# The first layer's beginning reordered: GpSimd's copies, the modulation units, the first weight split

## The chip, the core and the metric

The kernel runs on one core of a Trainium2 chip. The metric is the device time of one execution in microseconds (us), as the median of several executions. Before the change it was 1766.61 us, from three executions of 1766.3, 1766.61 and 1771.61 us.

## What is computed

The reference chains two transformer blocks over 256 tokens of width 1024, all in fp32, with two layers each. The change lies at the very beginning of the first block's first layer:

```python
c_act = silu(c)                                   # one vector of 1024
mod = c_act @ w_ada + b_ada                       # 1024 x 6144 weights, six vectors of 1024
sh1, sc1, g1, sh2, sc2, g2 = split(mod, 6)
h = rmsnorm(x, norm1_w) * (1 + sc1) + sh1
u = h @ w_in                                      # 1024 x 5632 weights
...                                               # pooling, short convolution, q/k norm, rope, attention
x = x + g1 * (merged @ w_out)
h2 = rmsnorm(x, norm2_w) * (1 + sc2) + sh2
x = x + g2 * ((silu(h2 @ w_gate) * (h2 @ w_up)) @ w_down)
```

The second block (three kinds of attention and a mixture of 16 experts) follows it and is not touched.

## The kernel before, in words

**Engines and queues.** Each engine has its own instruction list, written out by hand, and semaphores tie them together. SP issues nearly all loads of weights, in one fixed order. GpSimd (POOL) issues small parameter copies. TensorE (PE) multiplies, ScalarE (ACT) makes the high halves, VectorE (DVE) the low halves and everything elementwise.

**Products in three terms.** A weight unit is 1 MB (128 partitions x 2048 fp32). It lands in one of three slots of `raw`; ACT copies it, rounded to the matmul type, to `whi` (`split` on ACT, its instruction on line 843); DVE computes `wlo` = raw - whi (`split` on DVE, line 1330), and only that frees the slot of `raw` for SP's next load. PE then does 24 matmuls of 128x512 for a unit (`product`, line 2212). The activations are treated alike: `ft` -> `xt_hi` by ACT (`high`, line 854) and `xt_lo` by DVE (`low`, line 1410).

**The modulation sums.** A vector of `mod` is the sum of four units of `w_ada`, 1 MB each. `early_ada(n)` on DVE multiplies the two rows of unit n by entries of `cact` and adds them into `acc` (lines 1313 and 1315). Units 0 to 3 make the first vector (the shift), units 4 to 7 the second (the scale), unit 8 begins the third. Below they are called sum units 0 to 8. Units 0 to 2 land in `raw`, units 3 to 8 in `raw_deep`, whose six slots are the same memory as `whi[0..2]` and `wlo[0..2]`. When a vector's four units are in, DVE raises `acc_done`, PE sums over the partitions (`sum_mod`, line 2191) and DVE adds the bias (`take_mod`, line 1352).

**What SP issues, in order:** the identity, `c`, sum unit 0, `x` (1 MB), sum units 1 to 7, weight units 0 and 1 of `w_in` (each when the sum unit in its slot of `raw` has been read), sum unit 8, five small constants, weight unit 2, weight unit 3 (when DVE's `split(0)` has freed its slot), weight unit 4 (when `split(1)` has), and so on around the ring.

**What GpSimd issues:** after four tiny copies of positions and two memsets, lines 764 to 772, at once and in a row: for both layers the q and k norm rows (`qkw`, 4 copies that spread a row over 128 partitions) and the pooling weights (`poolw`, 8 copies), then the two rows of `grow` (a row of 4 KB to each of 128 partitions, 512 KB a copy). `qkw` is first needed in step 7 of DVE's product loop, `grow` in step 9, `poolw` later still, by PE.

**DVE's order in the first layer** (from line 1575): `cact`, sum unit 0, the parameter columns, `mean_square` of both row tiles, `rsqrt` of both tiles (each five small instructions, lines 1365 to 1369, that wait for a square root of ACT), sum units 1 to 7, `take_mod(0)`, `take_mod(1)`, `norm_columns`, then

```python
normed(0); normed(1)          # ft, of banks 0 and 1
low_bank(0); split(0); low_bank(1)
normed(2); normed(3); low_bank(2); low_bank(3)
split(1); early_ada(2 * ADA)  # sum unit 8
dve.wait_ge(params_in, PARAMS)
```

(one instruction per line in the source), and then the loop over steps s, which begins with `split(s + 2)`; in step 0 the rope angles follow it, in step 3 the rope tables, in steps 5 to 8 the norm and rope of q and k.

**ACT's order** (from line 883): two squares, then root and `scale_rows` of tile 0, root and `scale_rows` of tile 1, a wait until both vectors are summed on DVE (`acc_done` 2), `split(0)`, four `high`, `split(1)`, and then the loop, which begins with `split(2)`.

**PE's order:** it turns the scaled rows (line 2245), sums vector 0, sums vector 1, and begins `product(0)` when banks 0 and 1 have their low halves, `product(1)` when banks 2 and 3 have.

Of the kernel before, what the change touches and what calls it, by code (L numbers as in the profile page):

```python
# [37 lines left out]
NT = T // P  # L38
# [3 lines left out]
RAW = 3  # L42
# [27 lines left out]
ADA = 4  # L70
# [177 lines left out]
def program(nc, A, out):  # L248
    with ExitStack() as top:
# [20 lines left out]
        xt_hi = sb("xt_hi", [P, KD, T], F32R, ctx=turned)  # L270
# [481 lines left out]
        @block.gpsimd  # L752
        def _(pool):
            for i, name in enumerate(("positions", "positions_2")):
                for t in range(NT):
                    pool.dma_start(posi[:, i, t:t + 1],
                                   A[name][0, P * t:P * (t + 1)].rearrange("(p a) -> p a", a=1)).then_inc(positions_in, 16)
            pool.memset(ones[:, :], 1.0).then_inc(zeroed, 1)
            pool.memset(poolw[:, :, :, :], 0.0).then_inc(zeroed, 1)

            pool.wait_ge(zeroed, 2)
            for l in range(LAYERS):
                for i, name in enumerate(("q_norm_w", "k_norm_w")):
                    pool.dma_start(qkw[:, l, i, :], A[name][l].partition_broadcast(P)).then_inc(params_in, 16)
                for g in range(4):
                    h = 64 * (g % 2)
                    pool.dma_start(poolw[h:h + 64, l, g // 2, h:h + 64], A["pool_w"][l, g, :, :]).then_inc(params_in, 16)
            for l in range(LAYERS):

                pool.wait_ge(*x_final.at(l, 0))  # L770
                for i, vec in enumerate((2, 5)):
                    pool.dma_start(grow[:, i, :],
                                   A["b_ada"][l, D * vec:D * (vec + 1)].partition_broadcast(P)).then_inc(grow_in.sem, 16)

            def norm_rows(gain, bias):
                pool.dma_start(lnw[:, 0, :], gain.partition_broadcast(P)).then_inc(lnw_in.sem, 16)
                pool.dma_start(lnw[:, 1, :], bias.partition_broadcast(P)).then_inc(lnw_in.sem, 16)

            pool.wait_ge(*acc_read.at(LAYERS - 1, 6))
            norm_rows(A["ln_in_g_2"], A["ln_in_b_2"])  # L780
            pool.wait_ge(*x_final.at(LAYERS, 0))

            pool.memset(rw[:, :, :], 0.0).then_inc(rw_zero, 1)
            pool.dma_start(mask2[:, :], A["c_mask2"]).then_inc(params2_in, 16)
            pool.dma_start(tri[:, :], A["c_tri"]).then_inc(params2_in, 16)
            pool.dma_start(slots[:, :], A["c_slot"]).then_inc(params2_in, 16)
            for l in range(LAYERS):
                for dst, src in ((cg[:, l, 0:CQ], A["mla_q_norm_g_2"]), (cg[:, l, CQ:CQ + CKV], A["mla_kv_norm_g_2"]),
                                 (lamr[:, l, 0, :], A["diff_lam_q1_2"]), (lamr[:, l, 1, :], A["diff_lam_q2_2"]),
                                 (lamr[:, l, 2, :], A["diff_lam_k1_2"]), (lamr[:, l, 3, :], A["diff_lam_k2_2"]),  # L790
                                 (subg[:, l, :], A["diff_subln_g_2"]), (fbias[:, l, :], A["fox_f_bias_2"])):
                    pool.dma_start(dst, src[l].partition_broadcast(P)).then_inc(params2_in, 16)
            pool.wait_ge(rw_zero, 1)
            for k in range(KD // 2):
                pool.dma_start(rw[:, 2 * k:2 * k + 2, 0:NE],
                               A["router_w_2"][2 * P * k:2 * P * (k + 1), :].rearrange("(p j) n -> p j n", j=2)).then_inc(params2_in, 16)
            pool.dma_start(fold[:, :], A["c_fold"]).then_inc(params2_in, 16)
            pool.dma_start(rbias[:, :], A["router_bias_2"].partition_broadcast(P)).then_inc(params2_in, 16)
            for l in range(LAYERS):

                pool.wait_ge(*h_ready.at2(l, 0))

                pool.sem_inc(rows_free, 1)
                norm_rows(A["ln1_g_2"][l], A["ln1_b_2"][l])
                for s in (S2_OUT, S2_OUT + 1):
                    _, units, cols = weights2(s, l)
                    part, _, read, _ = ring2(s)

                    pool.wait_ge(*hi_done.at2(l, s + 1))
                    pool.tensor_tensor(slot(wlo, s % SPLIT, units, cols), parts_of(part, units, cols),  # L810
                                       slot(whi, s % SPLIT, units, cols).bitcast(F32), ALU.subtract).then_inc(read.sem, 1)
                pool.wait_ge(*h_ready.at2(l, 2))
                pool.sem_inc(rows_free, 1)
                norm_rows(A["ln2_g_2"][l], A["ln2_b_2"][l])
# [6 lines left out]
        def _(act):  # L821
# [13 lines left out]
            for l in range(LAYERS):  # L835
# [47 lines left out]
                if l == 0:  # L883
                    for t in range(NT):
                        square(t)
                    for t in range(NT):
                        root(NORM1 + t, t, t + 1)
                        scale_rows(NORM1, t)
                    act.wait_ge(*acc_done.at(0, 2))
                    split(0)  # L890
                    for b in range(4):
                        high(X_NORM1 + b, xt_hi[:, 2 * b:2 * b + 2, :])
                    split(1)
                else:

                    act.wait_ge(*x_final.at(l - 1, 5))
                    square(0)
                    root(NORM1, 0, 1)
                    scale_rows(NORM1, 0)
                    act.wait_ge(*x_final.at(l, 0))  # L900
                    square(1)
                    high_tile(X_NORM1, 0, 0)
                    root(NORM1 + 1, 1, 2)
                    split(1)
                    high_tile(X_NORM1 + 1, 0, 1)
                    scale_rows(NORM1, 1)
                    for h in range(2):
                        high_tile(X_NORM1 + 2 + h, 1, h)
# [304 lines left out]
        def _(dve):  # L1213
# [46 lines left out]
            for l in range(LAYERS):  # L1260
# [312 lines left out]
                if l == 0:  # L1573
                    dve.wait_ge(csig_ready, 1)
                    lk(dve.tensor_tensor(cact[:, :], mp[:, 2, 0:KD], csig[:, :], ALU.mult))
                    early_ada(0)
                    dve.wait_ge(params_t, LAYERS)
                    for i in range(LAYERS):
                        dve.tensor_copy(pcol[:, i, :], mp[:, i, 0:PC_ROWS]).then_inc(params_ready, 1)
                    dve.wait_ge(params_ready, LAYERS)  # L1580
                    for t in range(NT):
                        mean_square(0, t)
                    for t in range(NT):
                        rsqrt(NORM1 + t, t, t + 1)
                    for n in range(1, 2 * ADA):
                        early_ada(n)
                    take_mod(0)
                    take_mod(1)
                    norm_columns(0, 0)

                    def normed(b):
                        f = X_NORM1 + b
                        bank_done(f)
                        for k in range(2):
                            c = 2 * b + k
                            ins = dve.tensor_scalar(ft[:, f % 2, T * k:T * (k + 1)], mp[:, b, T * k:T * (k + 1)],
                                                    scol[:, 0, c:c + 1], modc[:, 0, c:c + 1], ALU.mult, ALU.add)
                            if k == 0:
                                lk(ins)
                        ins.then_inc(ft_ready.sem, 1)  # L1600

                    def low_bank(b):
                        low(X_NORM1 + b, xt_hi[:, 2 * b:2 * b + 2, :], xt_lo[:, 2 * b:2 * b + 2, :])

                    normed(0)
                    normed(1)
                    low_bank(0)
                    split(0)
                    low_bank(1)
                    normed(2)  # L1610
                    normed(3)
                    low_bank(2)
                    low_bank(3)
                    split(1)
                    early_ada(2 * ADA)
                    dve.wait_ge(params_in, PARAMS)
                else:
                    norm_tail(X_NORM1, 0, 0, NORM1, 0, lambda: split(1))
                qkcur, poolcur = qkw[:, l, :, :], poolw[:, l, :, :]
                for s in range(10):  # L1620
# [4 lines left out]
                        angles()  # L1625
                    if l == 0 and s == 3:
                        rope()
                    if 5 <= s < 9:
                        qk_norm_rope(s - 5)
                    if s == 9:  # L1630
# [1145 lines left out]
```

## Time and profile before

| what | before |
|---|---|
| median of three executions | 1766.61 us (1766.3 to 1771.61) |
| profiled execution, span from first to last instruction | 1763.0 us |
| PE busy | 1579.6 us, 90% of the span |
| DVE busy | 938.6 us, 53% |
| ACT busy | 619.9 us, 35% |
| bytes moved | 427.65 MB, mean 243 GB/s |

The profile is of one execution; its own time is not listed apart from its span, which is 3.6 us below the median of the three (what lies around the span is the start and the end of the program). Two matters are read from it here: the first 90 us in order of time, where the change lies, and the DMA queues in that stretch (q1 carries SP's loads, q0 GpSimd's copies, q10 ACT's). A row of the timeline gives the start, the duration, engine and line, output <- inputs, the shape and the count, and in brackets how long the engine sat idle before it and what ended that.

### The profile page before, as it was taken

What the parts mean: (1) busy time and instruction counts of PE and PEld (TensorE: products, weight loads), DVE (VectorE), ACT (ScalarE), POOL (GpSimd) and SP (SyncE); (2) the same over time, 40 slices, a digit from 0 to 9 for tenths busy, and PEclk for the clock granted to TensorE, in tenths of its full rate; (3) what the DMA queues carried; (4) which work ended last, traced back from release to release, by engine and by line L of the source; (5) the groups of instructions that cost most, each with busy time, mean ns of one, the idle gap of its engine ahead of it and who ended that gap; (6) DMA issues with size and microseconds to landing.
All of it is one profiled execution on the core that took longest, in us unless ns stands there. A gap on an engine that the chain in (4) does not pass through costs nothing.

```text
span 1763.0 us, 18871 instructions
## 1 busy us (share of the span) xinstructions
PE 1579.6 (90%) x7463; PEld 1084.8 (62%) x7463; DVE 938.6 (53%) x1410; ACT 619.9 (35%) x883; POOL 49.4 (3%) x66
## 2 busy tenths in 40 slices
PE   2889999999798999999979996999986996999995
PEld 2777877888676787788868773333335875433331
DVE  5897577874578657764566765111006786211102
ACT  2443534433344454443434642111113572111111
POOL 2000000000000000000030200000000010000000
PEclk8899999999899999999989897999998998899997
DMA  9686445975567534565555335999995417599994
GB/s 344 209 281 213 142 162 174 316 246 212 180 227 272 194 120 167 203 212 183 211 135 188 109 120 213 410 409 409 409 359 177 137 49 283 223 409 409 409 409 170
DMA packets 149963, 427.65 MB, mean 243 GB/s; under 512 B 8104, under 2 KB 16544, under 8 KB 149872
## 3 DMA queue, kind: packets, MB, share of 16 engines
q1 hardware_dynamic: 146192, 417.43, 64.4%
q0 software_dynamic: 3456, 8.87, 1.8%
q8 instruction: 64, 1.05, 0.2%
q14 instruction: 27, 0.22, 0.0%
q10 hardware_dynamic: 224, 0.07, 0.0%
HBM read 425.30 MB, written 1.05 MB: 242 GB/s over the span
## 4 chain that ended last, share of the span: by engine, by line
PE 61%; DVE 19%; SPq 7%; DMA 6%; ACT 4%; issue 3%; DVEq 0%; ACTq 0%
PE gp L2212 26%; PE gp L2615 9%; PE gp L2426 8%; SPq L735 6%; DVE wlo L1330 4%; PE gp L2634 4%; PE mp L2655 2%; DVE acc L1240 2%; DMA raw_more<-in_exp_w_up 2%; PE gp L2600 2%; DMA raw<-in_w_in 2%; ACT whi L843 2%; DMA raw_deep<-in_w_ada 1%; PE mp L2483 1%; PE mp L2482 1%
## 5 line engine op out<-in xcount | busy, mean ns | idle before, releaser
L1330 DVE TENSOR_TENSOR wlo<-raw,whi 128x2048 fp32r<-128x2048 f32 (+1 forms) x132 | 289.2, 2194 | 201.4 <-ACT whi L843 199.5
L843 ACT ACTIVATE whi<-raw 128x2048 fp32r<-128x2048 f32 (+1 forms) x132 | 241.7, 1835 | 309.4 <-PE gp L2212 157.9
L2212 PE MATMUL gp<-whi,xt_hi 128*128 128x512 f32 (+1 forms) x800 | 318.3, 398 | 21.7 <-DVE xt_lo L1391 8.4
L2212 PE MATMUL gp<-wlo,xt_hi 128*128 128x512 f32 (+1 forms) x800 | 310.4, 388 | 0.0
L2212 PE MATMUL gp<-whi,xt_lo 128*128 128x512 f32 (+1 forms) x800 | 310.4, 388 | 0.0
L2212 PEld LDWEIGHTS gp<-whi,xt_hi 128*128 128x128 f32 x800 | 154.0, 192 | 64.0 <-issue 13.1
L2212 PEld LDWEIGHTS gp<-whi,xt_lo 128*128 128x128 f32 x800 | 153.7, 192 | 31.0
L2212 PEld LDWEIGHTS gp<-wlo,xt_hi 128*128 128x128 f32 x800 | 154.2, 193 | 29.2 <-issue 1.0
L2079 DVE TENSOR_SCALAR pr<-slots,key,dg 128x128 f32<-128x128 f32 x64 | 19.3, 344 | 262.2 <-PE gp L2645 262.2
L2426 PE MATMUL gp<-whi,xt_hi 128*128 128x512 f32 (+1 forms) x224 | 86.2, 385 | 5.9 <-DVE xt_lo L1780 3.1
L1240 DVE SCALAR_TENSOR_TENSOR acc<-raw,cact,acc 128x1024 f32<-128x1024 f32 x69 | 88.4, 1282 | 1.9 <-DMA raw<-in_w_ada 0.5
L2093 DVE TENSOR_TENSOR pr<-pr,gp 64x512 f32<-64x512 f32 x32 | 21.7, 679 | 123.2 <-ACT pr L1160 123.2
L2426 PE MATMUL gp<-wlo,xt_hi 128*128 128x512 f32 (+1 forms) x224 | 84.8, 378 | 0.0
L2426 PE MATMUL gp<-whi,xt_lo 128*128 128x512 f32 (+1 forms) x224 | 84.6, 378 | 0.0
L1154 ACT ACTIVATE cgc<-gp 128x256 f32<-128x256 f32 x32 | 12.3, 384 | 187.3 <-PE gp L2645 187.3
L1257 DVE TENSOR_TENSOR wlo<-raw,whi 128x2048 fp32r<-128x2048 f32 (+3 forms) x32 | 59.5, 1859 | 33.9 <-ACT whi L1025 32.6
L2212 PE MATMUL gp<-whi,at_hi 128*128 128x512 f32 x176 | 70.5, 401 | 1.3 <-DVE at_lo L1428 1.3
L2212 PE MATMUL gp<-wlo,at_hi 128*128 128x512 f32 x176 | 69.6, 395 | 0.0
L2212 PE MATMUL gp<-whi,at_lo 128*128 128x512 f32 x176 | 69.5, 395 | 0.0
L2634 PE MATMUL gp<-raw_deep,pr 128*64 128x512 f32 x288 | 65.4, 596 | 1.5 <-ACT pr L1155 1.5
L1025 ACT ACTIVATE whi<-raw 128x2048 fp32r<-128x2048 f32 (+3 forms) x36 | 57.5, 1601 | 25.1 <-PE gp L2426 13.5
L2655 PE MATMUL mp<-pr,cgc 64*128 64x512 f32 x256 | 63.6, 615 | 2.8 <-ACT pr L1165 2.8
(402 smaller groups left out, 2359.9 us busy)
## 6 DMA issues: line engine op xcount, KB each, us to landing
raw<-in_w_in SPq DMA_DIRECT2D x60, 1024.0 KB, 5.9
raw<-in_w_ada SPq DMA_DIRECT2D x42, 1024.0 KB, 5.5
raw_deep<-in_exp_w_down SPq DMA_DIRECT2D x36, 1024.0 KB, 16.9
raw_deep<-in_exp_w_gate SPq DMA_DIRECT2D x30, 1024.0 KB, 14.6
raw_deep<-in_exp_w_up SPq DMA_DIRECT2D x30, 1024.0 KB, 16.7
raw<-in_w_gate SPq DMA_DIRECT2D x20, 1024.0 KB, 5.1
raw<-in_w_up SPq DMA_DIRECT2D x20, 1024.0 KB, 5.2
raw<-in_w_down SPq DMA_DIRECT2D x20, 1024.0 KB, 5.0
```

What stands on the lines that cost most here:

```text
L735: sp.dma_start(parts_of(part, units, cols), src).then_inc(there.sem, 16)
L843: act.activation(slot(whi, s % SPLIT, units, cols), slot(raw, g % RAW, units, cols), ACT.Copy).then_inc(hi_done.sem, 1)
L1025: act.activation(slot(whi, s % SPLIT, units, cols), parts_of(part, units, cols), ACT.Copy).then_inc(hi_done.sem, 1)
L1240: ins = dve.scalar_tensor_tensor(out=a, in0=w[:, k, :], scalar=c, in1=a, op0=ALU.mult, op1=ALU.add)
L1257: dve.tensor_tensor(slot(wlo, s % SPLIT, units, cols), parts_of(part, units, cols), slot(whi, s % SPLIT, units, cols).bitcast(F32), ALU.su ...
L1330: dve.tensor_tensor(slot(wlo, s % SPLIT, units, cols), slot(raw, g % RAW, units, cols), slot(whi, s % SPLIT, units, cols).bitcast(F32), AL ...
L2212: mm = pe.matmul(gp[:, q % 2, t, 0:wide], a[:, chunk, ts], w[:, unit, c0:c0 + wide], start=first and n == 0 and m == 0, stop=last and n == ...
L2426: mm = pe.matmul(gp[:, q % 2, t, 0:cols], a[:, chunk0 + unit, ts], w[:, unit, :], start=first and unit == 0 and m == 0, stop=last and unit ...
L2600: mm = pe.matmul(bank, h[:, t, P * c:P * (c + 1)], pick[:, t, :], start=t == 0 and h is h_hi, stop=t == 1 and h is h_lo)
L2615: mm = pe.matmul(bank[columns, :], a[:, chunk0 + c, column0:column0 + CAP], w[:, c, :], start=first and c == 0, stop=last and c == 3)
L2634: mm = pe.matmul(bank_y[CAP * n:CAP * (n + 1), :], ag[:, CAP * chunk:CAP * (chunk + 1)], w[:, c, COLS * n:COLS * (n + 1)], start=chunk == ...
L2655: mm = pe.matmul(mp[:, 2 * t + half, :], back[rows, P * t:P * (t + 1)], yx[rows, :], start=e == 0, stop=e == NE - 1)
```

## The change

There are four edits, all of the first layer alone. GpSimd waits for `acc_done` 2 before its 14 copies of `qkw`, `poolw` and `grow`. DVE does sum unit 1 ahead of `mean_square` and sum unit 2 ahead of `rsqrt`. DVE's `split(0)` moves from behind `low_bank(0)` to between `take_mod(0)` and `take_mod(1)`, and its wait for the parameter copies moves from ahead of the loop to step 5. ACT does both roots and then both `scale_rows`; its `split(0)` waits for the reading of sum unit 3 (whose slot of `raw_deep` is `whi[0]`) instead of `acc_done` 2, and its `split(1)`, behind a wait for the reading of sum unit 4, moves ahead of the last two `high`.

```diff
             pool.memset(poolw[:, :, :, :], 0.0).then_inc(zeroed, 1)
 
             pool.wait_ge(zeroed, 2)
+
+            pool.wait_ge(*acc_done.at(0, 2))
             for l in range(LAYERS):
                 for i, name in enumerate(("q_norm_w", "k_norm_w")):
                     pool.dma_start(qkw[:, l, i, :], A[name][l].partition_broadcast(P)).then_inc(params_in, 16)
@@ ACT
                     for t in range(NT):
                         root(NORM1 + t, t, t + 1)
+                    for t in range(NT):
                         scale_rows(NORM1, t)
-                    act.wait_ge(*acc_done.at(0, 2))
+
+                    act.wait_ge(early_read, RAW + 1)
                     split(0)
-                    for b in range(4):
+                    for b in range(2):
                         high(X_NORM1 + b, xt_hi[:, 2 * b:2 * b + 2, :])
+                    act.wait_ge(early_read, RAW + 2)
                     split(1)
+                    for b in range(2, 4):
+                        high(X_NORM1 + b, xt_hi[:, 2 * b:2 * b + 2, :])
@@ DVE
                     dve.wait_ge(params_ready, LAYERS)
+                    early_ada(1)
                     for t in range(NT):
                         mean_square(0, t)
+                    early_ada(2)
                     for t in range(NT):
                         rsqrt(NORM1 + t, t, t + 1)
-                    for n in range(1, 2 * ADA):
+                    for n in range(3, 2 * ADA):
                         early_ada(n)
                     take_mod(0)
+                    split(0)
                     take_mod(1)
                     norm_columns(0, 0)
@@ DVE
                     low_bank(0)
-                    split(0)
                     low_bank(1)
@@ DVE
                     split(1)
                     early_ada(2 * ADA)
-                    dve.wait_ge(params_in, PARAMS)
@@ DVE, in the loop over s
+                    if l == 0 and s == 5:
+                        dve.wait_ge(params_in, PARAMS)
                     if 5 <= s < 9:
                         qk_norm_rope(s - 5)
```

## Rows read from the trace of the kernel before

**Rows 1.** The page: its first line.
```profile
span 1763.0 us, 18871 instructions
```

**Rows 2.** Stretches of 4 us: time, busy us (instructions) of PE, PEld, DVE, ACT, POOL; PEclk; DMA share; GB/s.
```profile
12.00:16.00 4.00, 0.50 (x2) 0.29 (x2) 0.68 (x4) 3.55 (x6) 0.00 (x0) 1.00 1.02 265
...
36.00:40.00 4.00, 0.12 (x1) 0.12 (x1) 3.78 (x4) 0.14 (x1) 0.00 (x0) 0.50 1.05 395
...
44.00:48.00 4.00, 0.00 (x0) 0.00 (x0) 3.93 (x6) 1.26 (x2) 0.00 (x0) 0.50 0.31 115
```

**Rows 3.** The chain that ended last, in order of time: start, duration, what.
```profile
65.84 2.21 DVE wlo L1330
68.07 5.07 DMA raw<-in_w_in
```

**Rows 4.** Timeline of DVE, ACT and PE, 13 to 60 us.
```profile
13.18 0.37 DVE L1579 COPY pcol<-mp 128x72 f32<-128x72 f32 x2 [3.16 <-PE mp L2177]
...
18.40 0.16 DVE L1365 RECIPROCAL rr<-rs 128x1 f32<-128x1 f32 x1 [1.31 <-ACT rs L864]
...
19.17 0.16 DVE L1369 TENSOR_TENSOR rr<-rr,rt 128x1 f32<-128x1 f32 x1
...
23.36 2.60 DVE L1315 SCALAR_TENSOR_TENSOR acc<-raw,cact,acc 128x1024 f32<-128x1024 f32 x2 [1.51 <-DMA raw<-in_w_ada]
26.68 2.60 DVE L1315 SCALAR_TENSOR_TENSOR acc<-raw_deep,cact,acc 128x1024 f32<-128x1024 f32 x2 [0.73 <-DMA raw_deep<-in_w_ada]
...
31.88 7.89 DVE L1315 SCALAR_TENSOR_TENSOR acc<-raw_deep,cact,acc 128x1024 f32<-128x1024 f32 x6 [0.29 <-DMA raw_deep<-in_w_ada]
...
39.86 1.91 ACT L843 ACTIVATE whi<-raw 128x2048 fp32r<-128x2048 f32 x1 [19.34 <-DVEq L1323]
...
43.49 0.17 DVE L1352 TENSOR_TENSOR modc<-gp,pcol 128x8 f32<-128x8 f32 x1 [3.41 <-PE gp L2191]
...
43.89 2.21 DVE L1596 TENSOR_SCALAR ft<-mp,scol,modc 128x256 f32<-128x256 f32 x4
...
46.61 2.28 DVE L1330 TENSOR_TENSOR wlo<-raw,whi 128x2048 fp32r<-128x2048 f32 x1
48.81 0.68 DVE L1410 TENSOR_TENSOR xt_lo<-ft,xt_hi 128x512 fp32r<-128x512 f32 x1
...
49.60 0.76 PE L2212 MATMUL gp<-whi,xt_hi 128*128 128x512 f32 x1 [6.14 <-DVE xt_lo L1410]
...
54.06 2.29 DVE L1330 TENSOR_TENSOR wlo<-raw,whi 128x2048 fp32r<-128x2048 f32 x1 [1.11 <-ACT whi L843]
56.27 0.75 DVE L1313 TENSOR_SCALAR acc<-raw_deep,cact 128x1024 f32<-128x1024 f32 x1
...
58.37 2.29 DVE L1330 TENSOR_TENSOR wlo<-raw,whi 128x2048 fp32r<-128x2048 f32 x1
```

**Rows 5.** Issues at 2.58, 13.70, 20.42 and 37.77 us: output<-input, queue, count, KB, us to landing.
```profile
raw<-in_w_ada SPq DMA_DIRECT2D x1, 1024.0 KB, 16.5
...
raw_deep<-in_w_ada SPq DMA_DIRECT2D x1, 1024.0 KB, 23.2
...
raw<-in_w_in SPq DMA_DIRECT2D x1, 1024.0 KB, 19.2
...
raw<-in_w_in SPq DMA_DIRECT2D x1, 1024.0 KB, 11.9
```

**Rows 6.** Timeline of POOL, 4 to 12 us: its first and its last copies here.
```profile
4.50 0.54 POOL L764 DMA_DIRECT2D qkw<-in_q_norm_w  x1 [0.29 <-POOL poolw L759]
...
10.87 1.11 POOL L772 DMA_DIRECT2D grow<-in_b_ada  x2
```

**Rows 7.** DMA queues from 4 to 26 us: packets, MB, share of 16 engines.
```profile
q1 hardware_dynamic: 1671, 6.48, 78.1%
q0 software_dynamic: 783, 1.31, 21.3%
```

**Rows 8.** The grow copies, issued 10.87 to 11.98 us: as in rows 5, median to landing.
```profile
grow<-in_b_ada POOLq DMA_DIRECT2D x2, 512.0 KB, 11.8
```

## The prediction

> **What bounds the kernel now.** The page comes first. Its span is 1763.0 us [rows 1], 3.6 us under the median of 1766.61 us; the sum below is a difference of two spans and is taken from the median as it stands. The change touches only the first 60 us, so the windows come next [rows 2]: the DMA engines' share is full from 4 to 44 us (1.02 and 1.05 in two of these stretches) and then falls to 0.31, while PE does little before 48 us. This is a stage of loads and DVE. In it one stretch stands out: 12 to 16 us moved 265 GB/s at full share, 36 to 40 us 395.
>
> The chain of waits says who carries what is won there. Behind the change it runs through DVE's `split(3)` at 65.84 and from there into a load of `w_in` at 68.07 that needed the slot freed [rows 3]. So what counts is how early DVE ends `split(2)` and the work behind it, not how early PE starts. The place to read the gain is `split(2)`, which began at 58.37 [rows 4].
>
> The timeline gives the order ahead of that [rows 4]. Sum unit 2 began when it landed (23.36, after 1.51 idle), unit 3 too (26.68, 0.73 idle), unit 5 (31.88, 0.29 idle): DVE follows the loads closely. Both sums were in at 31.88 + 7.89 = 39.77. `take_mod(1)` began 3.72 later (43.49, 3.41 of it idle, waiting for PE's sum), and PE's first product at 49.60, with `split(0)` in between (46.61 to 48.81, 2.20). Then DVE lost 1.11 waiting for ACT's half of `split(1)`, began it at 54.06, sum unit 8 at 56.27 and `split(2)` at 58.37.
>
> **The change, part by part.**
>
> *GpSimd's copies.* In before they are issued from 4.50 to 11.98 us [rows 6]. From 4 to 26 us their queue moved 1.31 MB and its packets took 21.3% of 22 us, 4.7 us of every DMA engine [rows 7]. At the price that the big loads pay in the same rows (78.1% of 22 us for 6.48 MB, 2.65 us per MB) the bytes alone would be 3.5 us. Unit 1 was issued at 2.56 and landed 16.5 us later, at 19.06; unit 7, issued at 13.69, at 36.89; weight unit 0, issued at 20.41, at 39.61; weight unit 2, issued at 37.76, at 49.66 [rows 5]. With the queue's own time off, all that lands after 23 us lands 4.7 earlier; I take this rather than 3.5, since the engines were at full share at only 265 GB/s, so the small packets cost more than their bytes. The Trainium skill (DMA: Bandwidth & Descriptors, "Anatomy of one DMA") gives the moving part as bytes over 436 GB/s, an estimate of 3.0 us here; by it the sum would be 1761.2, and the row of the queue speaks for more.
>
> *Units 1 and 2 moved ahead.* They cost nothing of themselves (2.60 each, as before), but without them the earlier landings would be lost behind the norm. The norm's small instructions are 0.19 apart (18.40 to 19.17 over four [rows 4]), so `mean_square` takes 0.4 and the two `rsqrt` 1.9. These 1.9 now lie in DVE's path, behind unit 2. Their roots on ACT are ready by then. Unit 2 lands at 23.36 - 4.7 = 18.7 and ends at 21.3, if unit 1 has landed by 15.7, 3.4 of its 16.5 us earlier. Then 1.9 for `rsqrt` (23.2), 2.60 for unit 3 (25.8), 2.10 for unit 4 (a vector's first unit, as unit 8 shows: 58.37 - 56.27), 7.9 for units 5 to 7: 35.8. Unit 7 lands at 32.2, so DVE no longer waits. Gain: 39.8 - 35.8 = **4.0**.
>
> *Split(0) into the wait for the second sum.* Weight unit 0 lands at 39.61 - 4.7 = 34.9, ACT's half takes 1.91 (36.8), DVE's 2.28 (39.1). `take_mod(1)` can begin at 35.8 + 3.72 = 39.5. So it is hidden with 0.4 to spare, and **2.2** leave the path between `take_mod(1)` and PE. `low_bank(1)` then waits about 0.15 for ACT's `high`. PE starts at 39.5 + 6.11 - 2.20 + 0.15 = 43.6.
>
> *Split(1) ahead of ACT's last two `high`.* It is done before DVE wants it: the **1.1** goes. `high(2)` ends 1.91 later for it, but DVE is in `normed(3)` then. Weight unit 1 comes a unit after weight unit 0, near 37.5, in time.
>
> *The wait for the parameters* moves to step 5, past 75 us. The copies begin at 35.8 now, their last issue at 35.8 + 7.5 = 43.3, and grow took 11.8 us to land [rows 8]: 55. Nothing waits. Behind GpSimd's new wait stand only these copies.
>
> *What the moved copies hit.* They come among weight unit 1, sum unit 8, the constants and weight unit 2. The first three have slack (unit 8 is wanted at 49). Weight unit 2 would land at 49.66 - 4.7 = 45.0; with the copies' 4.7 put back ahead of it, at 49.7, as before. ACT's half then ends at 51.65. DVE without waiting would begin `split(2)` at 58.37 - 4.0 - 2.2 - 1.1 + 0.15 = 51.2. Cost: **0.45**. That is the late thing next. The bounds: nothing, if weight unit 2 passes ahead of the copies; and at most both grow copies ahead of it (last rival).
>
> Sum: 4.0 + 2.2 + 1.1 - 0.15 - 0.45 = 6.7 us. PE is no bar: it starts 6.0 earlier, 24 matmuls on each of two units cover DVE's split(1) and split(2). Later stages follow by releases of slots, none by a clock of its own, so I carry all of it: 1766.6 - 6.7 = **1759.9 us**. With 3.5 as the price, the sums come at 36.9 or so and 1.2 less is won there, but weight unit 2 is in time: 5.95, 1760.7. The best: units never late, DVE working on from the end of the parameter columns, 13.6 [rows 4]; 13.6 + 2.6 + 0.4 + 2.6 + 1.9 + 2.6 + 2.1 + 7.9 = 33.7, 2.1 more, and weight unit 2 not held up: 7.15 + 2.1 = 9.25, 1757.4.
>
> **The rivals.**
>
> *The copies were not the cause.* If the loads were late by their own start or by a slow engine, nothing lands sooner, and `rsqrt` now delays DVE behind unit 2: 23.4 + 2.6 + 1.9 + 2.6 + 2.1 + 7.9 = 40.5, 0.7 later than before. The two edits of the splits still give 2.2 + 1.1 - 0.15; copies ahead of weight unit 2 cost 0.4. Gain 2.0: 1764.6 us. For it: unit 7 waited 23.2 us in a queue that was full anyway. Against it: the slow stretch of 12 to 16 us falls just where the copies are in flight. Then the change, as far as the copies go, does not do what it says.
>
> *Slower: weight unit 2 held behind the moved copies.* The place is ACT's `split(2)`. The gain is gone when it lands at 49.25 + 7.15 = 56.4, and the kernel is slower by 0.3% when it lands at 61.7. The grow copies are issued from 42.2; if weight unit 2 waited for them at 11.8 us a landing, it would come at 54 to 55, a gain near 2; if they took twice that, at 66, and the time would be 1776 us. For it: a copy issued at 10.87 was 11.8 us under way while loads stood beside it. Against it: weight unit 2 is then the last of the big loads, and behind 44 us the engines were at 0.31 [rows 2]. The Trainium skill (same page, "Queues, rings and completion order") says that each DMA engine takes turns between the queues it has work for, which would let copies slow a load, and a load not wait for their end; no row here shows the turns themselves.
>
> *Larger gain,* the best case above: 1757 to 1759 us.
>
> **How the numbers follow.** About 0.3%, 5.3 us, is what can be told from no change (the three executions lie that far apart): faster means under 1761.3, slower over 1771.9. The forecast with prices of 3.5 to 4.7 lies at 1759 to 1761.2, chance 0.54; the larger gain 0.11; copies not the cause 0.18 (within 0.3%); weight unit 2 held up so that 2 us or none remain 0.11 (within); held longer 0.06 (slower). So faster 0.65, same 0.29, slower 0.06. The range is 1757 to 1764.6: it takes in the best case and the first rival and leaves out about 0.17.
>
> **What would show it.** Right: no row of queue q0 between 4 and 34 us; unit 1 landing near 15.5; `acc_done` 2 near 36; DVE's `split(0)` between the two `take_mod`; PE's first product near 43.6; no idle time ahead of `split(1)`; `split(2)` on DVE near 51.6. Wrong: sums still in after 39 us (the copies were not it), or ACT idle for a load ahead of `split(2)` until past 53, or a chain behind 70 us that is not shifted by what `split(2)` was.

## The result, and the profile after

The changed kernel took 1755.61 us (median of four executions, 1753.62 to 1757.70) beside 1766.98 us (1766.30 to 1771.61) for the kernel before on the same chip: 11.4 us faster. The ratio of the means, as everywhere below, is 0.9930, 95% interval 0.9915 to 0.9945, so 0.55% to 0.85%. It is 4.3 us under the forecast of 1759.9 and 1.4 us under the lower end of its range. The direction was right and the size was not. One later execution of the changed kernel (run 5) took 4745.5 us, for a reason that is not known, and is left out of every number here. The profiled span fell by 9.5 us, from 1763.0 [rows 1] to:

```profile
span 1753.5 us, 18873 instructions
```

This execution took 1755.35 us, so 1.85 us lie around its span, and for the kernel before 1.77 (run 10). Of the 3.6 us between the first span of the kernel before and its median, then, only about half is the start and the end of the program; for the rest, the profiled execution was a faster one than the median.

Four stretches of 4 us of the changed kernel, the first and the last of them those of rows 2 (columns as there):

```profile
12.00:16.00 4.00, 0.00 (x0) 0.00 (x0) 2.33 (x4) 2.67 (x5) 0.00 (x0) 1.00 1.03 415
36.00:40.00 4.00, 1.67 (x8) 1.58 (x8) 2.64 (x7) 0.63 (x1) 4.00 (x9) 0.50 1.07 343
40.00:44.00 4.00, 2.24 (x5) 1.82 (x6) 3.83 (x8) 3.30 (x4) 1.99 (x4) 0.50 1.04 278
44.00:48.00 4.00, 4.00 (x12) 3.16 (x11) 3.88 (x4) 2.19 (x2) 0.00 (x0) 0.60 0.90 252
```

The slow stretch of 12 to 16 us is gone: 415 GB/s where it was 265 [rows 2], at the same full share. PE works without a gap in 44 to 48 us, where it did nothing before [rows 2]. The DMA queues from 4 to 26 us, as in rows 7:

```profile
q1 hardware_dynamic: 2207, 8.52, 97.8%
...
q0 software_dynamic: 112, 0.00, 0.4%
```

The copies are out of that stretch, and the loads moved 8.52 MB in it instead of 6.48 [rows 7]. The loads issued at 2.56, 10.54, 13.48 and 30.16 us (sum units 1 and 7, weight units 0 and 2), as in rows 5:

```profile
raw<-in_w_ada SPq DMA_DIRECT2D x1, 1024.0 KB, 11.2
...
raw_deep<-in_w_ada SPq DMA_DIRECT2D x1, 1024.0 KB, 18.6
...
raw<-in_w_in SPq DMA_DIRECT2D x1, 1024.0 KB, 18.3
...
raw<-in_w_in SPq DMA_DIRECT2D x1, 1024.0 KB, 12.9
```

So unit 1 landed at 13.8 (19.06 before), unit 7 at 29.1 (36.89), weight unit 0 at 31.8 (39.61) and weight unit 2 at 43.1 (49.66) [rows 5]: 5.3, 7.8, 7.8 and 6.6 us earlier. Most of weight unit 0's 7.8 is already in its issue (13.48 for 20.41); under way it was 18.3 us for 19.2. The timeline of DVE, ACT, PE and POOL in the changed kernel, 11 to 60 us (start, duration, what, idle before):

```profile
11.84 0.37 DVE L1586 COPY pcol<-mp 128x72 f32<-128x72 f32 x2 [1.98 <-PE mp L2187]
13.84 2.61 DVE L1322 SCALAR_TENSOR_TENSOR acc<-raw,cact,acc 128x1024 f32<-128x1024 f32 x2 [1.63 <-DMA raw<-in_w_ada]
...
16.73 2.60 DVE L1322 SCALAR_TENSOR_TENSOR acc<-raw,cact,acc 128x1024 f32<-128x1024 f32 x2
21.16 2.60 DVE L1322 SCALAR_TENSOR_TENSOR acc<-raw_deep,cact,acc 128x1024 f32<-128x1024 f32 x2
...
24.77 9.21 DVE L1322 SCALAR_TENSOR_TENSOR acc<-raw_deep,cact,acc 128x1024 f32<-128x1024 f32 x7
...
34.21 2.28 DVE L1337 TENSOR_TENSOR wlo<-raw,whi 128x2048 fp32r<-128x2048 f32 x1
37.71 0.17 DVE L1359 TENSOR_TENSOR modc<-gp,pcol 128x8 f32<-128x8 f32 x1 [1.21 <-PE gp L2201]
...
45.03 2.29 DVE L1337 TENSOR_TENSOR wlo<-raw,whi 128x2048 fp32r<-128x2048 f32 x1
...
49.34 2.29 DVE L1337 TENSOR_TENSOR wlo<-raw,whi 128x2048 fp32r<-128x2048 f32 x1
...
56.72 2.29 DVE L1337 TENSOR_TENSOR wlo<-raw,whi 128x2048 fp32r<-128x2048 f32 x1
...
44.30 1.90 ACT L845 ACTIVATE whi<-raw 128x2048 fp32r<-128x2048 f32 x1
...
41.76 0.76 PE L2222 MATMUL gp<-whi,xt_hi 128*128 128x512 f32 x1 [4.09 <-issue]
...
34.60 0.54 POOL L766 DMA_DIRECT2D qkw<-in_q_norm_w  x1 [30.40 <-DVEq L1330]
...
40.88 1.10 POOL L774 DMA_DIRECT2D grow<-in_b_ada  x2
```

Read it against rows 4. DVE waits 1.63 us for unit 1 and for no load after it; it works on to 24.77 + 9.21 = 33.98, when both sums are in; before, that was 39.77. `split(0)` (34.21) stands in the wait for PE's second sum, and 1.21 of that wait's 3.41 us is left. `split(1)` begins without idle time. `split(2)`, the place named for reading the gain, begins at 49.34 instead of 58.37: **9.03 us earlier**.

What became of the 9 us behind this stage is read from the same DVE instruction in both kernels. Two splits and the first instruction of the layer norm near 1320 us, in the kernel before:

```profile
208.56 2.29 DVE L1330 TENSOR_TENSOR wlo<-raw,whi 128x2048 fp32r<-128x2048 f32 x1 [3.52 <-ACT whi L843]
224.17 2.29 DVE L1330 TENSOR_TENSOR wlo<-raw,whi 128x2048 fp32r<-128x2048 f32 x1
...
1322.71 2.48 DVE L2109 SCALAR_TENSOR_TENSOR cen<-x,mp 128x512 f32<-128x512 f32 x4 [12.57 <-PE mp L2655]
```

and in the changed one:

```profile
199.69 2.29 DVE L1337 TENSOR_TENSOR wlo<-raw,whi 128x2048 fp32r<-128x2048 f32 x1 [3.63 <-ACT whi L845]
216.27 2.29 DVE L1337 TENSOR_TENSOR wlo<-raw,whi 128x2048 fp32r<-128x2048 f32 x1
...
1314.66 2.48 DVE L2119 SCALAR_TENSOR_TENSOR cen<-x,mp 128x512 f32<-128x512 f32 x4 [12.57 <-PE mp L2665]
```

The shift is 8.9 us, 7.9 us and 8.05 us in these two profiles. One microsecond is lost between the first and the second pair. Two stretches of 6 us of the kernel before show the granted clock at that place (the column behind POOL):

```profile
212.00:218.00 6.00, 5.06 (x22) 4.12 (x21) 2.67 (x7) 1.09 (x2) 0.00 (x0) 0.72 0.46 174
218.00:224.00 6.00, 6.00 (x28) 4.98 (x27) 4.19 (x5) 4.15 (x5) 0.00 (x0) 1.00 0.00 0
```

and the two that answer to them in the changed kernel:

```profile
203.00:209.00 6.00, 5.17 (x22) 4.20 (x22) 3.06 (x8) 1.69 (x4) 0.00 (x0) 0.60 0.53 175
209.00:215.00 6.00, 6.00 (x24) 4.84 (x23) 2.72 (x4) 2.45 (x4) 0.00 (x0) 0.83 0.00 0
```

In both kernels the granted clock falls to its lower level (1.2 GHz) near the end of attention, behind 32 small matmuls of 128x1 (3.68 us). A mean of 0.72 over 6 us is 3.4 us at that half clock; 0.60 and 0.83 are 6.8 us (estimates from these rows). So PE did 24 matmuls in 6 us of busy time where it did 28, and four at 6.00/28 us each are 0.9 us. The change need not be the cause: the changed version of run 9 had 1.00 again in the second stretch, and the kernel before had, in its second profile (run 10),

```profile
218.70:224.70 6.00, 6.00 (x24) 4.86 (x23) 2.83 (x5) 2.57 (x4) 0.00 (x0) 0.85 0.00 0
```

How far the shift can be followed behind this place is told by runs 5 and 10 below.

### The profile page after: what moved, and what is told of

Read it like the earlier page. It is cut to its first block, busy times and chain, and to the rows that moved or that the text cites. A ratio compares the mean times of both kernels' runs of the same rounds, so it can differ in the third digit from the quotient of the medians.

```text
span 1753.5 us, 18873 instructions
## 1 busy us (share of the span) xinstructions
PE 1576.0 (90%) x7463; PEld 1084.7 (62%) x7463; DVE 938.4 (54%) x1410; ACT 620.1 (35%) x883; POOL 49.3 (3%) x66
## 3 DMA queue, kind: packets, MB, share of 16 engines
q8 instruction: 64, 1.05, 0.2%
HBM read 425.30 MB, written 1.05 MB: 243 GB/s over the span
## 4 chain that ended last, share of the span: by engine, by line
PE 61%; DVE 19%; SPq 7%; DMA 5%; ACT 4%; issue 3%; DVEq 0%; ACTq 0%
PE gp L2222 26%; PE gp L2625 9%; PE gp L2436 8%; SPq L735 6%; DVE wlo L1337 4%; PE gp L2644 4%; PE mp L2665 2%; DMA raw_more<-in_exp_w_up 2%; PE gp L2610 2%; DVE acc L1247 2%; DMA raw<-in_w_in 2%; ACT whi L845 2%; PE mp L2255 1%; DVE acc L1322 1%; DVE ft L1388 1%
```

## The experiments

**Theory:** the whole of the 7.8 us by which weight unit 0 landed earlier is the copies'. **Rivals:** the landings came earlier for other reasons, or the rest of the change would have won most of it without them. The expectations number the theories. Except where said, each edit is against the changed kernel, and "later" and "earlier" are against it too. `split(2)` at 49.34 and weight unit 0 at 31.8 are the marks.

### 1. copies_early: all the rest of the change, copies as before

```diff
-            pool.wait_ge(*acc_done.at(0, 2))
             for l in range(LAYERS):
                 for i, name in enumerate(("q_norm_w", "k_norm_w")):
```

> The changed kernel with GpSimd's 14 copies issued at once again, as before; all else as changed. Theory 1 (the copies alone delayed the loads, by some 7.7 us and not by the 4.7 of their queue's packet time): sum unit 2 lands near 23.3 again (16.3 in the changed kernel), and since the norm now lies behind it, both sums are in near 40.5 and DVE's split(2) begins near 55.9 (49.34 changed, 58.37 before); time about 1764.5. Theory 2 (the copies cost 4.7, the other 3 us of earlier landings come from the reordering or from the day): sum unit 2 lands near 20.5, both sums in near 37.5, split(2) near 53, time about 1761.

1761.89 us against 1766.51, ratio 0.9971 (0.9961 to 0.9981). Two lines of DVE's timeline in this kernel:

```profile
19.02 2.61 DVE L1321 SCALAR_TENSOR_TENSOR acc<-raw,cact,acc 128x1024 f32<-128x1024 f32 x2 [5.96 <-DMA raw<-in_w_ada]
...
55.59 2.29 DVE L1336 TENSOR_TENSOR wlo<-raw,whi 128x2048 fp32r<-128x2048 f32 x1
```

Unit 1 landed at 19.0 again, unit 2 at 22.9 and weight unit 0, issued at 19.79 with 19.7 us to landing, at 39.5. Nothing but GpSimd's wait differs, so the copies' place is the cause of the later landings, all 7.7 us of weight unit 0. DVE now idles 5.96 us ahead of unit 1, the sums are in at 40.25, and `split(2)` comes 2.8 us earlier than before. The forecast's first rival had priced just this case, the rest of the change without earlier loads, with the sums at 40.5. The landings decide between the theories and the time does not: 4.6 us of gain in the median, against 2.8 at `split(2)`, would by itself have spoken for theory 2 (1761).

### 2. copies_late_alone: the kernel before with GpSimd's wait alone

```diff
             pool.wait_ge(zeroed, 2)
+            pool.wait_ge(*acc_done.at(0, 2))
             for l in range(LAYERS):
```

> The kernel before with GpSimd's wait alone. Theory 1: all landings as in the changed kernel (unit 1 at 13.7, unit 2 at 16.3, weight unit 0 at 31.8), but DVE does the norm first and begins unit 1 near 18, so both sums are in near 36.2 (39.77 before, 33.98 changed) and split(2) begins near 54.8; time about 1763.4. Theory 2: landings between, unit 2 near 18.7 and weight unit 0 near 35; DVE begins unit 1 near 18.5, sums in near 36.7, split(2) near 55.3; time about 1764.

1763.67 us, ratio 0.9989 (0.9977 to 1.0002). From DVE's timeline:

```profile
18.38 5.35 DVE L1316 SCALAR_TENSOR_TENSOR acc<-raw,cact,acc 128x1024 f32<-128x1024 f32 x4
...
55.32 2.29 DVE L1331 TENSOR_TENSOR wlo<-raw,whi 128x2048 fp32r<-128x2048 f32 x1
```

Weight unit 0 landed at 13.81 + 18.3 = 32.1, almost as in the changed kernel, as theory 1 has it. But DVE took up unit 1 only at 18.38, behind the norm, although it had landed by about 14. So the sums (36.7) and `split(2)` came where theory 2 had put them, since DVE's own order and not a load set its start. By its interval the time can't be told from that of the kernel before. In the profile this edit alone moves `split(2)` by 3.05 us, the rest alone by 2.8 (run 1), and both by 9.0: 3.2 us are won only by the two together. Early landings are worth something only to an engine that is free for them.

### 3 and 4. grow_early and small_early: which copies

grow_early issues the two `grow` copies (512 KB each) at once and keeps the twelve small ones behind the wait; small_early does the opposite, by moving the wait line:

```diff
@@ grow_early
+            for l in range(1):
+                pool.wait_ge(*x_final.at(l, 0))
+                for i, vec in enumerate((2, 5)):
+                    pool.dma_start(grow[:, i, :],
...
             pool.wait_ge(*acc_done.at(0, 2))
...
-            for l in range(LAYERS):
+            for l in range(1, LAYERS):
@@ small_early
-            pool.wait_ge(*acc_done.at(0, 2))
             for l in range(LAYERS):
                 for i, name in enumerate(("q_norm_w", "k_norm_w")):
...
+            pool.wait_ge(*acc_done.at(0, 2))
             for l in range(LAYERS):
                 pool.wait_ge(*x_final.at(l, 0))
```

> The changed kernel with the two 512 KB copies of grow issued at once (4.5 us) and the 12 small copies late. Theory 1a (the small packets are what costs: two thirds of the queue's packets, a fifth of its bytes): unit 2 lands near 18.5 and weight unit 0 near 34.5 (16.3 and 31.8 changed, 23.3 and 39.6 before), split(2) near 51.5. Theory 1b (the bytes cost): unit 2 near 22, weight unit 0 near 38, split(2) near 54.5.

> The changed kernel with the 12 small copies issued at once and the two copies of grow late. Theory 1a (small packets): unit 2 lands near 21.5 and weight unit 0 near 37, split(2) near 54. Theory 1b (bytes): unit 2 near 17.7, weight unit 0 near 33.4, split(2) near 50.5.

One execution each: 1758.74 and 1761.31 us. The queues of grow_early from 4 to 26 us, and the window from 4 us to the landing of weight unit 0 at 34.2:

```profile
q1 hardware_dynamic: 1946, 7.51, 87.0%
q0 software_dynamic: 400, 1.05, 12.0%
```

```profile
4.00:34.20 30.20, 6.18 (x34) 5.91 (x34) 19.40 (x30) 7.42 (x11) 1.27 (x3) 0.98 1.01 393
```

The same of small_early, where weight unit 0 landed at 37.2, with its stretch of 12 to 16 us:

```profile
q1 hardware_dynamic: 1914, 7.41, 87.8%
q0 software_dynamic: 491, 0.26, 11.0%
```

```profile
12.00:16.00 4.00, 0.50 (x2) 0.29 (x2) 0.37 (x2) 3.44 (x5) 0.00 (x0) 1.00 1.01 249
...
4.00:37.20 33.20, 6.03 (x34) 5.76 (x34) 19.56 (x30) 7.41 (x11) 6.92 (x13) 0.97 1.01 367
```

And of the changed kernel, to its landing at 31.8:

```profile
4.00:31.80 27.80, 6.04 (x34) 5.77 (x34) 19.42 (x30) 7.41 (x11) 0.20 (x1) 0.97 1.00 390
```

The queue of SP's loads (q1) in the same windows, from 4 us to the landing of weight unit 0, in small_early (to 37.2) and in the changed kernel (to 31.8):

```profile
q1 hardware_dynamic: 3587, 11.87, 93.2%
...
q1 hardware_dynamic: 3146, 10.81, 99.0%
```

Both kinds have about the same packet time: 12.0% of 22 us is 2.6 us, 11.0% is 2.4. They do not cost the same. `grow` makes weight unit 0 land 2.4 us later (`split(2)` at 51.74), which is its packet time. The twelve small copies, a quarter of the bytes, make it 5.4 us later (`split(2)` at 54.58), over twice theirs. Together that is 7.8, all that was won. These are the numbers given for 1a.

Where the 5.4 us are is worked out from the last columns. Until weight unit 0 had landed, the changed kernel moved 27.80 x 390 = 10.84 MB, grow_early 11.87 and small_early 12.18. grow_early moved 1.03 MB more, its own copies, at the same rate. small_early moved 1.34 MB more, of which the copies are only 0.26; 1.06 MB more came by SP's own queue (11.87 for 10.81), and as all that SP issued ahead of weight unit 0 is the same in both, this belongs to loads queued behind it and was moved ahead of its end. At 390 GB/s that is 0.7 us for the copies and 2.7 for the later loads. The last 2.0 us are the lower rate (12.18 MB would take 31.2 us at 390 instead of 33.2), to be seen in the stretch of 12 to 16 us: 249 GB/s at full share. One reading is that the small rows held up some of the 16 engines while the others went on with later loads. The trace adds the engines up, so that is not shown. The Trainium skill (DMA: Bandwidth & Descriptors, "Two DMAs through the same engine are not ordered") says that nothing orders DMAs across the 16 engines; the 1.06 MB agree with it.

### 5. changed_again: the changed kernel once more

No edit.

> The changed kernel once more, for its time alone. The two profiles side by side show everything behind the first product 9.0 us earlier up to 195 us and 8.0 earlier from there to 1326 us. If that is the whole effect, the median of more runs lies 8 to 9 us under that of before, near 1758, and the 11.4 between the first medians was scatter. If the end of the kernel gained too (the two profiles differ by 9.4 there), it lies near 1755.5.

1756.55 us (five executions, 1756.17 to 1756.91) against 1766.73, ratio 0.9939 (0.9921 to 0.9958); span 1755.1, `split(2)` at 49.58. Over both sets the changed kernel's median is 1756.2 us, 10.4 us under 1766.6, the median of all 49 executions of the kernel before. That lies between what was expected for the two readings, so it did not tell them apart.

### 6 and 7. split0_back and split1_back: the two splits undone

```diff
@@ split0_back, DVE
                     take_mod(0)
-                    split(0)
                     take_mod(1)
...
                     low_bank(0)
+                    split(0)
                     low_bank(1)
@@ split1_back, ACT
                     split(0)
-                    for b in range(2):
+                    for b in range(4):
                         high(X_NORM1 + b, xt_hi[:, 2 * b:2 * b + 2, :])
                     act.wait_ge(early_read, RAW + 2)
                     split(1)
-                    for b in range(2, 4):
-                        high(X_NORM1 + b, xt_hi[:, 2 * b:2 * b + 2, :])
```

> The changed kernel with DVE's split(0) put back between low_bank(0) and low_bank(1). If the move took 2.2 us off DVE's path (it fills the wait for PE's second sum), the second take_mod stays at 37.7, with 3.4 idle ahead of it, and split(2) begins 2.2 later, at 51.5. Rival: another wait takes its place (ACT's high halves, the load of weight unit 2), and split(2) begins by 50.

> The changed kernel with ACT's split(1) put back behind all four high. If ACT's order was worth 1.1 less 0.15, DVE is idle 1.1 us ahead of its split(1) again and split(2) begins near 50.3 (49.34 changed). Rival: with the loads so early the order is worth nothing, split(2) stays within 0.2 of 49.34.

One execution each: 1759.60 and 1759.18 us. From DVE's timeline of split0_back:

```profile
38.20 0.17 DVE L1359 TENSOR_TENSOR modc<-gp,pcol 128x8 f32<-128x8 f32 x1 [3.41 <-PE gp L2201]
...
51.89 2.29 DVE L1337 TENSOR_TENSOR wlo<-raw,whi 128x2048 fp32r<-128x2048 f32 x1
```

and of split1_back:

```profile
46.21 2.29 DVE L1335 TENSOR_TENSOR wlo<-raw,whi 128x2048 fp32r<-128x2048 f32 x1 [1.11 <-ACT whi L845]
```

Without the first move the wait of 3.41 us is back whole, and `split(2)` is 2.55 us later; 0.5 of it was there already, since unit 1 began 0.5 later in that execution (14.33). That leaves 2.1. Without the second, the wait of 1.11 us is back, and `split(2)` stands at 50.52, 1.18 later.

### 8. units_back: sum units 1 and 2 behind the norm again

```diff
                     dve.wait_ge(params_ready, LAYERS)
-                    early_ada(1)
                     for t in range(NT):
                         mean_square(0, t)
-                    early_ada(2)
                     for t in range(NT):
                         rsqrt(NORM1 + t, t, t + 1)
-                    for n in range(3, 2 * ADA):
+                    for n in range(1, 2 * ADA):
                         early_ada(n)
```

> The changed kernel with sum units 1 and 2 put back behind the row norm on DVE, the copies late. If the loads now land so early that DVE is the bound of this stage, unit 1 begins at 18.4 as in the run with the late copies alone, both sums are in at 36.7 (33.98 changed) and split(2) begins 2.7 later, near 52.0. Rival: the loads still set the end of the sums, then the sums are in within 1 us of 33.98.

One execution, 1757.07 us. From DVE's timeline:

```profile
15.63 0.16 DVE L1372 RECIPROCAL rr<-rs 128x1 f32<-128x1 f32 x1
16.48 5.35 DVE L1322 SCALAR_TENSOR_TENSOR acc<-raw,cact,acc 128x1024 f32<-128x1024 f32 x4
```

This was a miss: `split(2)` came at 50.15, 0.8 later, where 52.0 was expected. The sums were in at 34.81, within the rival's 1 us of 33.98, but not for its reason, since no load held DVE up. I had taken unit 1 to begin at 18.4, as in run 2. It began at 16.48. ACT still did both roots ahead of both `scale_rows`, and so the second row norm (from 15.63) followed the first without waiting for the first `scale_rows`: the two norms, 2.25 us from start to start in run 2, stood 0.85 apart here. The other 0.5 of the 1.9 is no part of any edit: `x` landed 0.5 earlier in this execution than in run 2 (11.04 and 11.54). Between run 2 and the changed kernel lie 2.7 us in the time of the sums (36.7 to 33.98); by this run ACT's order of the roots is 1.4 of them, the moved units 0.8 and the landing of `x` 0.5.

### 9. angles_early: the stretch that now bounds, worked on

In the changed kernel the angles for the rotation stand on DVE between `split(2)` and `split(3)` (51.55 to 56.7, rows not shown). This version does them in DVE's three idle times: behind sum unit 0, behind the parameter columns and behind `split(0)`. `freq` is loaded by GpSimd first, and ACT takes the sine behind its `split(0)`. The lines that these replace are left out below.

```diff
@@ GpSimd, first
+            pool.dma_start(freq[:, :], A["c_freq"]).then_inc(freq_in, 16)
@@ ACT
                     split(0)
+                    act.wait_ge(ang_ready, 1)
+                    act.activation(angk[:, :, :, :], ang[:, :, :, :], ACT.Sin).then_inc(rope_ready, 1)
@@ DVE
                     early_ada(0)
+                    angles_1()
...
                     dve.wait_ge(params_ready, LAYERS)
+                    angles_2()
                     early_ada(1)
...
                     split(0)
+                    angles_3()
                     take_mod(1)
...
                     if l == 0 and s == 0:
-                        angles()
+                        dve.wait_ge(consts_in, 16 * 4)
```

> The changed kernel with the rope angles (5.2 us of small DVE instructions between split(2) and split(3)) moved into DVE's idle time ahead of the sums and behind split(0), their constants loaded first by GpSimd, the sine behind ACT's split(0). If DVE's chain is still what sets the time up to PE's wait near 105 us, split(3) on DVE begins near 52.8 (56.72 changed), that wait shrinks and the time falls by 2 to 4 us against the changed kernel, to 1752 to 1754. Rival: PE, busy without a gap from 42 to 103 us, is the bound by now; split(3) comes earlier all the same, but the time stays within 1 us, or gets 0.7 longer, since the second take_mod is that much later.

1754.47 us (six executions, 1751.34 to 1756.64) against 1766.59, ratio 0.9932 (0.9920 to 0.9944); span 1751.0. From DVE's timeline, `split(2)` and `split(3)` as one row, and the first instruction of the later layer norm:

```profile
50.33 4.49 DVE L1341 TENSOR_TENSOR wlo<-raw,whi 128x2048 fp32r<-128x2048 f32 x2
...
1310.60 2.48 DVE L2126 SCALAR_TENSOR_TENSOR cen<-x,mp 128x512 f32<-128x512 f32 x4 [12.57 <-PE mp L2672]
```

`split(3)` begins at 52.5 instead of 56.72, although the angles cost 1.0 us ahead of `split(2)`. PE's one long wait for DVE near 105 us, for the `grow` instruction, shrank from 5.5 to 3.2 us: as expected, DVE's chain and not PE set the pace there. At the layer norm the kernel is 4.06 us ahead of the changed one's first profile (1314.66), at the end of the profile 2.5. The times do not show it. The median lies 1.7 us under the changed kernel's, between the 2 to 4 of the expectation and the rival's 1, the executions overlap, and beside the kernel before the ratios (0.9932 here, 0.9930 and 0.9939 for the changed kernel) are the same within their intervals. So the profile has this version ahead, and whether it is faster stays open.

### 10. before_again: the kernel before once more

No edit.

> The kernel before once more, for a second profile. If the first profile stands for it, sum unit 2 lands near 23.3, both sums are in near 39.8 and split(2) begins near 58.4, and the 10 us between the medians are not all won ahead of split(2). If the beginning differs from run to run, these lie up to 2 us later here and the first profile was a lucky one (its span with what lies around it is 1764.8, under the median).

One execution, 1761.27 us, span 1759.5, against 1763.0 in the first profile. In the first 60 us it was not faster but 0.7 later (`split(2)` at 59.06); the 4.2 us that it won against that came in the later stages. So one profile's end says little to within 3 us, and the beginning says much: between the two profiles of a kernel `split(2)` moved by 0.7 us here and by 0.24 in run 5. With two profiles of each kernel the gain at `split(2)` is 8.8 to 9.7 us. At the layer norm near 1315 us, which began at 1320.61 here and at 1317.21 in run 5, the four pairs give 3.4 to 8.05, and the spans 4.4 to 9.5.

### 11. small_by_act: the small copies early, by ACT's queue

```diff
@@ GpSimd
             pool.wait_ge(*acc_done.at(0, 2))
             for l in range(LAYERS):
-                for i, name in enumerate(("q_norm_w", "k_norm_w")):
-                    pool.dma_start(qkw[:, l, i, :], A[name][l].partition_broadcast(P)).then_inc(params_in, 16)
...
@@ ACT, behind the sigmoid
+            act.wait_ge(zeroed, 2)
+            for l in range(LAYERS):
+                for i, name in enumerate(("q_norm_w", "k_norm_w")):
+                    act.dma_start(qkw[:, l, i, :], A[name][l].partition_broadcast(P)).then_inc(params_in, 16)
...
```

> The changed kernel with the 12 small copies issued early, near 7 to 11 us, but by ACT's hardware queue in place of GpSimd's; grow late. If the small packets delay the big loads whoever issues them, weight unit 0 lands near 37, as with GpSimd's early small copies (37.2; 31.8 changed). Rival: it is GpSimd's software queue that delays them, then weight unit 0 lands by 33.

One execution, 1760.09 us. Its ACT queue from 4 to 26 us, and the issue of weight unit 0 at 14.61:

```profile
q10 hardware_dynamic: 1360, 0.31, 6.6%
...
raw<-in_w_in SPq DMA_DIRECT2D x1, 1024.0 KB, 20.9
```

Weight unit 0 landed at 35.5, 3.7 us later than in the changed kernel: between the two expected cases, and so no verdict for either. The same small rows delay the loads from this queue too, by less than from GpSimd's (5.4); ACT issued them from 5.4 to 12.5 us, up to 1.3 later than GpSimd, and how much of the difference is that is not shown.

## Why the prediction was right in direction and short in size

**The step that failed** is the price in "GpSimd's copies": "With the queue's own time off, all that lands after 23 us lands 4.7 earlier". That the copies held up the loads was right (run 1); the term was mis-sized, and measured 7.7 to 7.8 us for weight unit 0. The queue's packet time gave 2.6 for `grow`, which is right to 0.2, and 2.4 for the twelve small copies, where 5.4 went. The rate of 265 GB/s at full share was read as a reason for 4.7 rather than 3.5; it was a sign that the copies held back more than their own packets. The estimate from the Trainium skill (DMA: Bandwidth & Descriptors, "Anatomy of one DMA"), 3.0 us by bytes, was further off: at that rate `grow` would cost 2.4, as it did, and the small copies 0.6.

**The sums** were to come 4.0 earlier and came 5.8 earlier, at 33.98. That is the forecast's best case (33.7, "units never late, DVE working on"), which had a chance of 0.11. With unit 2 at 16.3 instead of 18.7, DVE waited for no load again. That the two numbers meet is in part luck: DVE did wait for unit 1, until 13.84, and the parameter columns, from whose end the best case is reckoned, came at 11.84 and not at 13.18 [rows 4]. What stood in the sum as 1.9 for `rsqrt` took 1.8, from the end of unit 2 (19.33) to unit 3 (21.16). Of the 5.8, the late copies alone give 3.05 (run 2), and the norm's new order beside them 2.2 of the other 2.7 (run 8). That ACT's order of the roots was worth 1.4 (run 8) stood nowhere in the working, though the sum used its result ("Their roots on ACT are ready by then"); the moved units, without which the landings "would be lost behind the norm", were worth 0.8 beside it.

**`split(0)` and `split(1)`**, 2.2 and 1.1, measured 2.1 and 1.2 by undoing each. From the sums to `split(2)` it was 18.60 us before and 15.36 after: 3.24 less, where 2.2 + 1.1 - 0.15 = 3.15 was forecast.

**The moved copies** were to cost 0.45 through weight unit 2 and cost nothing. It landed at 43.1 rather than 49.7, ACT's half ended at 44.30 + 1.90 = 46.20, and DVE wanted it at 49.34. The last `grow` copy was issued by 41.98, 1.1 us ahead of that landing. So the rivals on weight unit 2 did not come about, nor did the slower end: there were 3.1 us to spare.

**The sum** with the measured terms is 5.8 + 3.24 = 9.0 us at `split(2)`, against 6.7 forecast: 1.8 from the copies' price, 0.45 from weight unit 2 and 0.1 from the splits. By "I carry all of it" this gives 1766.6 - 9.0 = 1757.6, still inside the range. So the mis-sized price is most of the error, but what put the time under the range is more than it: the medians differ by 10.4 us over all runs, 1.4 more than the first profiles' `split(2)`, and by 11.4 in the first set. The carry itself is borne out by these medians and not by the profiles, whose later stages differ between two executions of one kernel by more than the rest that is to be explained (3.4 to 8.05 us of shift near 1315 us, run 10). What the 1.4 is stays open.

**Signs named ahead:** no copies between 4 and 34 us (the 112 packets left are of the positions), `split(0)` between the two `take_mod`, no idle time ahead of `split(1)`: all there. Unit 1 near 15.5, the sums near 36, PE near 43.6, `split(2)` near 51.6: 13.8, 34.0, 41.8 and 49.3, each early by 1.7 to 2.3, as one landing too late in the sum makes them. The chain behind 70 us, named as a sign of being wrong, was shifted by 8.9 near 200 us, much as `split(2)` was; beyond that the profiles scatter. Two readings of the rows are off and bear on nothing: PE was busy for 3.45 of the 4 us from 40 to 44, with its second sum, and the DMA share from 4 to 8 us was 0.92.

## What to carry to other kernels

Price a small transfer beside large loads by what the loads lose, not by its own packets: a low rate at full share is the sign, and the bytes moved until one given load has landed show the size. Freeing the loads and freeing the engine that uses them are one change; here, at `split(2)`, each alone gave about 3 us and both 9. When a wait is filled with work (as `split(0)` did here), look for what else on that engine could stand in the idle times ahead of it; the angles made the next split 4.2 us earlier, though the times do not show a gain.

## What was not expected of the hardware

- Twelve copies of 16 or 32 KB (0.26 MB, 2.4 us of packet time per engine) delayed a 1 MB load by 5.4 us, and two of 512 KB (1.05 MB, 2.6 us) by 2.4 us.
- With the small copies in flight, 1.06 MB more of later loads were moved before an earlier one had landed than without them, though all were issued in order on one queue.
- The DMA share reads full (1.01) at 249 GB/s as at 415 (1.03): the share doesn't tell a queue of small rows from one of large ones.
